# Recurrent block and feed-forward tails reordered, history copied from PSUM, a seventh convolution buffer

## The edit

- The recurrent block has a new order of steps. Casts of chunks 0 and 1 of the next half stand earlier, convolutions 2 and 3 stand ahead of the scans, and output projections move.
- The last three columns of a chunk, its history for the next token block, are copied by ScalarE from PSUM instead of by GpSimd from XB. GpSimd only puts the old history into XB (step "hi").
- There are seven convolution buffers in place of six. To make room, the lambda vectors of the attention move from the constants to a transfer of their own, and one unused mask goes.
- In the last group of each feed-forward the ups run by token block too: four ups and then eight downs of a block, with the norms of the block before between the ups. A norm's squares of chunks 0 to 3 are a step of their own ("sq"). In the first feed-forward, the first three projections and first two convolutions of the recurrent block lie in the last token block.

```diff
...
-            if s == 0:
-                yield ("rg_weights",)
-            for tb in range(NTB):
-                for mo in range(KD):
-                    yield "down", s, gi, mo, tb
-                    if (s, tb, mo) == (0, 2, 3):
-                        yield "n2", 1, 0
-                if s:
-                    for st in norm_behind(OUT_NORM[s], tb):
-                        yield st
-                elif tb == 1:
-                    yield "n1", 1, 0, 7
-                    yield ("setup",)
-                elif tb == 2:
-                    yield "n1", 1, 1, 7
-                    yield "xm", 0, 0
-                    yield "xm", 0, 1
-
-
-def norm_behind(k, tb):
-
-    if tb >= 2:
-        yield "n2", k, tb - 2
-    if tb >= 1:
-        yield "n1", k, tb - 1, 7
+            continue
+        if s == 0:
+            yield ("rg_weights",)
+        k = OUT_NORM[s]
+        for tb in range(NTB):
+            if tb:
+                yield "sq", k, tb - 1
+            yield "up", s, grp[0], tb
+            if (s, tb) == (0, 3):
+                yield "xm", 0, 0, 6
+            yield "up", s, grp[1], tb
+            if tb:
+                yield "n1", k, tb - 1, 7
+            if (s, tb) == (0, 1):
+                yield ("setup",)
+            if tb >= 2:
+                yield "n2", k, tb - 2
+            if (s, tb) == (0, 3):
+                yield "hi", 0, 0
+                yield "xe", 0, 0, 6
+                yield "cv", 0, 0
+                yield "hi", 0, 1
+                yield "xm", 0, 1, 6
+            for m in grp[2:]:
+                yield "up", s, m, tb
+            if (s, tb) == (0, 3):
+                yield "xe", 0, 1, 6
+                yield "cv", 0, 1
+                yield "hi", 0, 2
+                yield "ca", 0, 0
+                yield "ca", 0, 1
+                yield "xm", 0, 2, 6
+                yield "xe", 0, 2, 6
+            for mo in range(KD):
+                yield "down", s, gi, mo, tb
+
+
+def norm1(k, tb, bank=7):
+
+    yield "sq", k, tb
+    yield "n1", k, tb, bank
 
 
 
@@ -192,20 +212,20 @@
-    for c in range(4):
-        yield "xe", 0, c
-        yield "cv", 0, c
-        if c < 2:
-            yield "xm", 0, c + 2
-        yield "ca", 0, c
-        if c == 1:
-            yield "gt", 0, 0
-            yield "gt", 0, 1
-            yield "gb", 0, 0, 6
-            yield "gb", 0, 1, 7
-    yield "n2", 1, 1
-    yield "xm", 1, 0
-    yield "xm", 1, 1
+    yield "gt", 0, 0
+    yield "gt", 0, 1
+    yield "cv", 0, 2
+    yield "hi", 0, 3
+    yield "xm", 0, 3, 6
+    yield "xe", 0, 3, 6
+    yield "ca", 0, 2
+    yield "cv", 0, 3
+    yield "hi", 1, 0
+    yield "ca", 0, 3
+    yield "gb", 0, 0, 6
+    yield "gb", 0, 1, 7
+    yield "xm", 1, 0, 0
+    yield "xm", 1, 1, 1
     for i in range(NHALF):
         j = i + 1
         more = j < NHALF
@@ -216,100 +236,101 @@
             yield "th", i, c
             yield "u", i, c
         if more:
-            yield "xe", j, 0
+            yield "xe", j, 0, 0
             yield "cv", j, 0
+            yield "hi", j, 1
         yield "ge", i, 0, 6
         if i % 2:
             yield "gb", i, 1, 7
         yield "gt", i, 2
         yield "gt", i, 3
         if more:
-            yield "xm", j, 2
+            yield "xm", j, 2, 0
         yield "ge", i, 1, 7
         yield "gb", i, 2, 6
-        if out:
-            yield "om", tb, 0, 7
         for c in range(2, 4):
             yield "th", i, c
             yield "u", i, c
         if more:
-            yield "xe", j, 1
+            yield "xe", j, 1, 1
             yield "cv", j, 1
-            yield "xm", j, 3
+            yield "hi", j, 2
+            yield "xm", j, 3, 1
+            yield "ca", j, 0
+            yield "ca", j, 1
         yield "ge", i, 2, 6
         last = 7 if i % 2 else 6
         yield "gb", i, 3, last
         yield "ge", i, 3, last
         if out:
-            yield "oe", tb, 0, 7
-            yield "om", tb, 1, 7
-            yield "om", tb, 2, 6
-
-        if i in (1, 3):
+            yield "om", tb, 0, 7
+            yield "om", tb, 1, 6
+
+        if i == 0:
+            yield "n2", 1, 1
+        elif i in (1, 3):
             yield "n2", 1, 2 + i // 2
         elif i in (5, 7):
             yield "n2", 2, i // 2 - 2
+        if out:
+            yield "oe", tb, 0, 7
+            yield "om", tb, 2, 7
         yield "ex", i, 0
-        yield "lm", i, 0
         if more:
-            yield "xe", j, 2
-            yield "ca", j, 0
-            yield "ca", j, 1
+            yield "xe", j, 2, 0
+            yield "cv", j, 2
+            yield "hi", j, 3
             yield "gt", j, 0
             yield "gt", j, 1
         if out:
-            yield "oe", tb, 1, 7
-            yield "om", tb, 3, 7
+            for mo in range(1, 3):
+                yield "oe", tb, mo, 7 - mo % 2
+                yield "om", tb, mo + 2, 7 - mo % 2
+        yield "lm", i, 0
         yield "sc", i, 0
         if out:
-            yield "oe", tb, 2, 6
-            yield "om", tb, 4, 6
+            yield "oe", tb, 3, 6
+            yield "om", tb, 5, 6
         yield "sc", i, 1
         if out:
-            yield "oe", tb, 3, 7
-            yield "om", tb, 5, 7
-        if more:
-            yield "cv", j, 2
-        if out:
-            yield "oe", tb, 4, 6
-            yield "om", tb, 6, 6
-            yield "oe", tb, 5, 7
-            yield "om", tb, 7, 7
+            for mo in range(4, 6):
+                yield "oe", tb, mo, 7 - mo % 2
+                yield "om", tb, mo + 2, 7 - mo % 2
         if more:
             yield "ca", j, 2
         yield "hg", i, 0
         yield "hg", i, 1
         yield "ex", i, 1
-        yield "lm", i, 1
-        if i == 0:
-            yield "n1", 1, 2, 7
-        elif i == 1:
-            yield "n1", 1, 3, 7
-        elif i % 2:
-            yield "n1", 2, i // 2 - 1, 7
         if more:
-            yield "xe", j, 3
-        if j + 1 < NHALF:
-            yield "xm", j + 1, 0
-            yield "xm", j + 1, 1
-        yield "sc", i, 2
-        if out:
-            yield "oe", tb, 6, 6
-        yield "sc", i, 3
-        if out:
-            yield "oe", tb, 7, 7
-        if more:
+            yield "xe", j, 3, 1
             yield "cv", j, 3
             yield "ca", j, 3
+            if j + 1 < NHALF:
+                yield "hi", j + 1, 0
+        yield "lm", i, 1
+        if out:
+            yield "oe", tb, 6, 7
+            yield "oe", tb, 7, 6
+        if i == 6:
+            for m in FGROUPS[0]:
+                yield "win", 1, m
+        if i == 1:
+            for st in norm1(1, 3):
+                yield st
+        elif i % 2:
+            for st in norm1(2, i // 2 - 1):
+                yield st
+        if j + 1 < NHALF:
+            yield "xm", j + 1, 0, 0
+            yield "xm", j + 1, 1, 1
+        yield "sc", i, 2
+        yield "sc", i, 3
         yield "hg", i, 2
         yield "hg", i, 3
         if more:
             yield "gb", j, 0, 6
             if i % 2:
                 yield "gb", j, 1, 7
-        if i == 6:
-            for m in FGROUPS[0]:
-                yield "win", 1, m
     yield "up", 1, 0, 0
     yield "up", 1, 1, 0
     for mo in range(KD):
...
@@ -576,7 +600,7 @@
         WRG = view(R2, 40960, BF16, (4, 2, 512))
         WRO = view(R2, 20480, BF16, (KD, D))
         XB = view(R2, 75776, F32, (NB + 4,))
-        XCR = [view(R2, o, F32, (NB,)) for o in (69632, 71680, 73728, 16384, 65536, 67584)]
+        XCR = [view(R2, o, F32, (NB,)) for o in (69632, 71680, 73728, 16384, 65536, 67584, 77888)]
         XCB = [view(R2, o, BF16, (NB,)) for o in (0, 4096)]
         AB = [view(R2, o, F32, (NB,)) for o in (49152, 51200, 53248, 55296)]
         GL = [view(R2, o, F32, (NB,)) for o in (18432, 36864, 38912, 10240)]
...
@@ -735,13 +761,13 @@
                         ins = matmul(PS(bank), WOUT[m % 10][:, mo * 128:(mo + 1) * 128], G[:, j, ts(tb)], j == 0, j == len(grp) - 1)
                     ins.then_inc(*down.up((s, gi, mo, tb)))
                 elif what == "xm":
-                    _, i, c = st
+                    _, i, c, bank = st
                     ch = 4 * (i % 2) + c
                     q.wait_ge(wri_in[0], 0)
                     q.wait_ge(normed, (1, i // 2, "mix_norm0", KD - 1))
-                    fill(c % 2, x_sb, (i, c))
+                    fill(bank, hist_out, (i, c))
                     for kc in range(KD):
-                        ins = matmul(PS(c % 2), WRX[:, kc, ch * 128:(ch + 1) * 128], XN0[:, kc, ts(i // 2)], kc == 0, kc == KD - 1)
+                        ins = matmul(PS(bank), WRX[:, kc, ch * 128:(ch + 1) * 128], XN0[:, kc, ts(i // 2)], kc == 0, kc == KD - 1)
                     ins.then_inc(*x_ps.up((i, c)))
                 elif what == "gb":
                     _, i, c, bank = st
@@ -855,18 +881,18 @@
 
             for st in walk():
                 what = st[0]
-                if what == "n1":
-                    _, k, tb, bank = st
```

(127 more changed lines are left out.)

2 lines of the change are left out of this document (removed).

## The computation

```python
def swiglu_ffn(u, w_in, w_out):
    gate, up = jnp.split(u @ w_in, 2, axis=-1)
    return (jax.nn.silu(gate) * up) @ w_out

def rglru_block(u, w_in, b_in, conv_w, conv_b, gate_w, gate_b, lam, w_out, b_out):
    y = u @ w_in + b_in
    gate_branch, xb = jnp.split(y, 2, axis=-1)
    gate_branch = jax.nn.gelu(gate_branch, approximate=True)
    xb = causal_depthwise_conv(xb, conv_w, conv_b)   # 4 taps
    g = jax.nn.sigmoid(jnp.einsum('bsnc,ncg->bsng', xblk, gate_w) + gate_b)  # xblk: xb in 4 blocks
    log_a = RG_C * gate_a * jax.nn.log_sigmoid(lam)
    a = jnp.exp(log_a)
    b = jnp.sqrt(-jnp.expm1(2.0 * log_a)) * (gate_x * xb)
    _, h = lax.associative_scan(_lin_rec_combine, (a, b), axis=1)
    return (h * gate_branch) @ w_out + b_out
...
for l in range(2):
    h = h + 0.5 * swiglu_ffn(rmsnorm(h, ffn1_norm[l]), ffn1_w_in[l], ffn1_w_out[l])
    u = rmsnorm(h, mix_norm[l])
    h = h + (rglru_block(u, ...) if l == 0 else diff_attn_layer(u, k1, k2, v, ...))
    h = h + 0.5 * swiglu_ffn(rmsnorm(h, ffn2_norm[l]), ffn2_w_in[l], ffn2_w_out[l])
return rmsnorm(h, final_norm)      # x: (8, 2048, 1024), D_FF 2816
```

## Baseline

| | |
|---|---|
| time, median of 3 runs | 3015.65 us (3015.39 to 3120.53) |
| profiled execution | 3016.55 us; span of its slowest core 3014.2 us |
| spans of the 8 cores | 3005.1 to 3014.2 us |
| busy: TensorE, VectorE, ScalarE, GpSimd | 2682.3 (89%), 1389.8 (46%), 916.3 (30%), 374.6 us (12%) |
| idle of TensorE before L694 matmuls | 255.5 us; ended by L1282 on GpSimd: 68.0 us |
| chain that ended last | TensorE 75%, VectorE 11%, ScalarE 5%, issue 4% |

### One profiled run, no edit

How to read it: one execution, slowest core, us unless ns; L and a number is a source line. 1 busy time by engine, 2 the same in 40 slices (tenths; PEclk the granted TensorE clock), 3 DMA queues, 4 the chain that set the end, 5 groups by cost and what they waited for, 6 DMA issues and landing times.

```text
span 3014.2 us, 33970 instructions; the slowest of 8 cores (3005.1 to 3014.2 us)
## 1 busy us (share of the span) xinstructions
PE 2682.3 (89%) x13549; PEld 1212.4 (40%) x13792; DVE 1389.8 (46%) x2325; ACT 916.3 (30%) x1758; POOL 374.6 (12%) x612
## 2 busy tenths in 40 slices
PE   5899999677779999997999999688887889999996
PEld 1344443233234444433444444355544444444442
DVE  1423443677744323455333336655555544442346
ACT  3111012466641110132101113266665663101113
POOL 0110010233321100101000000122111310101000
PEclk8999999888889999999999999799998899999998
DMA  7442272000034432502334304311112700534203
GB/s 158 46 49 21 34 103 36 1 1 1 0 42 52 47 35 28 57 15 27 38 37 47 43 1 139 78 36 21 30 25 67 154 1 1 60 39 49 35 8 112
DMA packets 230877, 133.61 MB, mean 44 GB/s; under 512 B 187840, under 2 KB 197312, under 8 KB 230592
## 3 DMA queue, kind: packets, MB, share of 16 engines
q0 software_dynamic: 200192, 82.85, 23.8%
q1 hardware_dynamic: 30528, 48.59, 5.0%
HBM read 189.08 MB, written 16.78 MB: 68 GB/s over the span
## 4 chain that ended last, share of the span: by engine, by line
PE 75%; DVE 11%; ACT 5%; issue 4%; DMA 2%; POOL 1%; SPq 1%; another core or an unknown queue 1%; DVEq 0%; ACTq 0%; POOLq 0%
PE ps L694 74%; DVE R L1005 6%; ACT R L854 4%; DVE R L1008 3%; DMA R<-ffn_w_in 1%; DVE R L1001 1%; SPq L1350 1%; POOL R L1282 1%; DVE EC L1209 0%; POOL R L1292 0%; DMA R<-diff_w_o 0%; ACT L854 0%; ACT EC L854 0%; DMA R<-R 0%
## 5 line engine op out<-in xcount | busy, mean ns | idle before, releaser
L694 PE MATMUL ps<-R 128*128 128x512 bf16 (+4 forms) x13201 | 2594.1, 355 | 255.5 <-POOL R L1282 68.0
L694 PEld LDWEIGHTS ps<-R 128*128 128x128 bf16 (+1 forms) x13440 | 1183.0, 99 | 1653.7 <-issue 230.4
L854 ACT ACTIVATE R<-ps 128x512 bf16<-128x512 f32 (+6 forms) x1148 | 569.8, 545 | 1782.6 <-PE ps L694 1710.6
L1008 DVE TENSOR_TENSOR R<-R,ps 128x512 bf16<-128x512 f32 x352 | 242.0, 688 | 996.0 <-ACT R L854 996.0
L1005 DVE SCALAR_TENSOR_TENSOR R<-ps,R 128x512 f32<-128x512 f32 x672 | 461.6, 691 | 207.2 <-PE ps L694 202.8
L1005 DVE SCALAR_TENSOR_TENSOR R<-R,EC 128x512 bf16<-128x512 f32 (+2 forms) x480 | 282.2, 645 | 28.5 <-ACT R L854 22.1
L1241 POOL DMA_DIRECT2D R<-ffn_w_in x88 | 110.4, 1277 | 1409.4 <-PE ps L694 1401.6
L854 ACT ACTIVATE R<-R 128x512 bf16<-128x512 f32 (+1 forms) x348 | 191.0, 621 | 127.0 <-PE ps L694 98.2
L1008 DVE TENSOR_TENSOR R<-ps,R 128x512 f32<-128x512 f32 x160 | 103.6, 686 | 146.4 <-PE ps L694 120.4
L1310 POOL TENSOR_TENSOR R<-R,EC 128x128 bf16<-128x128 bf16 x256 | 104.7, 425 | 433.9 <-ACT R L854 431.0
L694 PE MATMUL ps<-R,EC 128*128 128x512 bf16 x220 | 83.8, 431 | 58.4 <-ACT R L854 45.5
(11 more groups left out here) (29 smaller groups left out, 177.0 us busy)
## 6 DMA issues: line engine op xcount, KB each, us to landing
R<-ffn_w_in POOLq DMA_DIRECT2D x88, 512.0 KB, 7.7
R<-ffn_w_out POOLq DMA_DIRECT2D x88, 256.0 KB, 11.7
h_spill<-R SPq DMA_DIRECT2D x4, 2048.0 KB, 8.8
R<-R SPq DMA_DIRECT2D x256, 32.0 KB, 1.9
R<-h_spill SPq DMA_DIRECT2D x4, 2048.0 KB, 19.7
outT<-R SPq DMA_DIRECT2D x4, 2048.0 KB, 7.0
R<-xT SPq DMA_DIRECT2D x3, 2048.0 KB, 30.9
R<-rg_w_in POOLq DMA_DIRECT2D x2, 2048.0 KB, 26.7
```

What stands on the lines that cost most here:

```text
L694: return q.go(e.matmul(out, lhsT, rhs, start=first, stop=final, skip_group_check=shared))
L854: return q.go(e.activation(out, in_, func, bias=bias, scale=scale))
L1008: return q.go(e.tensor_tensor(out, in0, in1, op))
```

## Timing with the edit

Change in run time: -0.92%.

The changed kernel took 2990.04 us against 3018.84 us for the kernel before, a ratio of 0.9908 with a 95% interval of 0.989 to 0.9926: 28 us faster by that ratio, where 62 were forecast, and 2 us above the range. The span of the profiled execution's slowest core fell from 3014.2 to 2986.3 us. Some executions of most kernels here are several per cent longer than the rest; the ratios leave them out.

What follows compares the result with a forecast made beforehand. The prediction took TensorE to bound the kernel nearly everywhere except in the recurrent block. Its terms, 40 + 20 + 8 - 6, summed to 62 us; it forecast 2953 us, 8 times in 10 between 2922 and 2988.

Steps and rivals of the forecast that it cites:

- the cast stands behind the copy: Recurrent block, GpSimd's queue: casts of chunks 0 and 1 wait behind a history copy held by ScalarE; TensorE idles 10.96 us.
- 40 of the 68 us come off the time: Recurrent block: about 50 of 68 us of TensorE's cast waits removed, 10 given back to VectorE waits, 40 gained.
- The prediction's own worst case: Recurrent block: VectorE and ScalarE queues turn cast waits into equal waits; per-block waits in four feed-forwards cost 30 us: 3045 us.
- moving the first half's work is worth 20 us: First-half work moves into the feed-forward tail, where TensorE is busy anyway: 20 us from the waits before 600.
- a higher granted clock gives 8 us: Recurrent block: the granted clock of 0.87 should rise with fewer gaps, giving some 8 us.
- the regrouped tails lose 6 us: Feed-forward last groups: regrouping about neutral, short wait per token block, 5.38 us leaves the final tail; loss of 6 in all.

## Looking back

### Why the prediction was right in direction and wrong in size

**The main cause of the 28 us.** In the old order, GpSimd's copy of the three history columns of chunk 2 stood ahead of the bf16 casts of chunks 0 and 1, and waited for ScalarE. TensorE's gate matmuls waited 68.0 us in all, 11.0 at the longest, for these casts. Exchanging only these steps in the old kernel, casts first, took its time to 0.9951 (0.9929 to 0.9972), 15 us less; two halves of the recurrent block, one token block, went from 75.5 to 70.2 us, and the changed kernel has 69.4. Measured in the traces by the starts of the norm's sums, this exchange gave 14.6 us in the last six halves and 2.2 in the stretch ahead of them, from the first feed-forward's last group on; the whole change gave 18.3 and 8.9. The other 10 us come from the rest of the change. No run takes that rest apart, but it does not come without the seventh convolution buffer: with six, the changed kernel took 0.9963 (0.9949 to 0.9977), no less than the old kernel with the exchange alone.

**That the cast stands behind the copy: right.** Three ways round it (copy on ScalarE, casts moved, the whole new order) brought the cast waits from 68.0 to 10.1, 9.2 and 9.2 us. The Trainium skill ("PSUM — Partial Sum Buffer", section "Engine vs sequencer instructions") says that the queues of ScalarE, VectorE and GpSimd are strictly first in, first out; this trace agrees, with a cast of chunk 0 at 774.29 us that follows a copy held for 7.13 us, while its data were ready by 761.63. One reading was off: the prediction took 761.63 for the end of the second convolution, but it is that of chunk 0. GpSimd's step that waits for chunk 1 began at 765.77, so both casts could have run some 8.5 us earlier, and not 12.7:

```profile
765.77 0.58 POOL L1271 COPY R<-EC 128x3 f32<-128x3 f32 x1 [3.04 <-DVE R L1005]
```

**That 40 of the 68 us come off the time: the step that failed.** The prediction booked the cast waits as nearly additive: 50 of the 68 us removed, 10 given back to VectorE. The cast waits did fall to 9.2 us, but the waits for ScalarE grew from 17.9 to 56.2 us (43.9 + 12.3), by 38, and 30 of these 38 stand at the norm's sums, the matmuls that add up the squares for the next RMSNorm. They come directly behind the gates in TensorE's order. Before, they ran at once, because ScalarE made the squares while TensorE waited for the cast and ran the gates (its run of logs and squares, 10 activations from 774.65, ended at 779.96); now they wait 9 to 11 us themselves. The squares stand in ScalarE's queue behind the exps and logs of the half, which go in turns with VectorE's products. That chain takes about as long after as before: from its table load to the sums 13.4 us (766.84 to 780.24) and 14.1 us (746.22 to 760.31).

```profile
766.84 1.28 ACT L854 ACT_TABLE_LOAD   x1
...
774.65 5.31 ACT L854 ACTIVATE R<-R 128x512 f32<-128x512 f32 x10
```

and in the changed kernel:

```profile
746.22 1.28 ACT L880 ACT_TABLE_LOAD   x1
```

So one wait hid another that ended at most 3.2 us later: 777.05 for the gates and 780.24 for the sums in the kernel before. Removing this wait of 11 us, one in every two halves, gained the changed kernel nothing at its place; the gain came from the rest of the two halves (61.8 to 55.0 us), where cast waits of 6.0 and 0.6 us had stood. In the last six halves 39 us of cast waits went and 18.3 us came off the time. With 16 independent matmuls put ahead of the sums, two halves fell from 69.4 to 66.8 us and the kernel to 0.9883 (0.9862 to 0.9904; the changed kernel's interval, 0.989 to 0.9926, overlaps), so by the trace this wait is real and part of it can be filled. The prediction's own worst case, that in-order queues turn cast waits into other waits, is what happened to some two thirds of them (38 of 59 us), though for a norm's squares and not for convolutions or gates.

**That moving the first half's work is worth 20 us: mis-sized.** The stretch in which it lies became 8.9 us shorter, and not all of that is the moving: the casts exchanged alone in the old kernel took 2.2 us off the same stretch (192.3 to 190.1), and the changed kernel with six buffers, where that work is moved just as well, only 2.6 (189.7). What the moving is worth by itself was not tried. The moved work still waits in the same order on few buffers; between 530 and 615 us TensorE idled 3.42 and 4.79 us for ScalarE, and the first norm in the block then waits 10.52 us. Nor was there as much to win: of TensorE's waits between 515 and 600 us in the kernel before, only 14.3 us (2.22, 4.86, 2.73 and 4.49) were not for a cast, so even with all of these gone the rest of the 20 had to come out of cast waits.

**That a higher granted clock gives 8 us: mis-sized.** The granted clock of the recurrent block (532 to 850 us before, 532 to 824 after) went only from 0.87 to 0.89, and TensorE's busy time there from 220.86 us (893 matmuls) to 216.25 us (894), 4.6 less. These 4.6 us are part of the 18.3 and 8.9 above. TensorE still idles 75.8 of 292 us there, after 97.1 of 318: it became 26 us shorter, 21.4 of them idle time, where the two terms above (40 and 20) had 60.

**That the regrouped tails lose 6 us: about right, and slightly too dark.** They changed by +1.9, 0.0 and -1.9 us in the last three feed-forwards, and with the old tails put back there the kernel took 0.9915 of the time before, against 0.9908. Each token block pays 0.76 us for its last product and 0.34 us for the norm's squares, where the old tails waited for VectorE, 2.14 us at the longest; that these waits balance is read from the traces. What the new tail costs or gives in the first feed-forward was not tried.

**The parts of the change, judged apart.** The copy from PSUM on ScalarE helps the old order by the trace (71.8 against 75.5 us for two halves; the kernel took 0.9957, with an interval that reaches 1.0002) but not the new one: with the copy back on GpSimd the changed kernel measured 0.9896, with two halves in 68.3 us. The two remedies treat the same wait. The seventh buffer has no value by itself that was tried, but the new order depends on it: with six buffers, and the convolution of chunk 2 behind two scans again, the changed kernel took 0.9963.

### What to carry to other kernels

A wait that ends right before another instruction's data become ready hides that second wait: before booking the first as a gain, look in the same queue for the time at which the next few instructions could have started, and book only the difference. When an in-order engine holds a ready operation behind a blocked small copy, exchange the two in the order first; here that alone gave 15 us, more than half of what a rewrite of the order gave.

### What the runs showed of the hardware that was not expected

The tails by token blocks alternate silu with log and exp, so ScalarE loads its tables 56 times in place of 35, and is busy 71.8 instead of 44.9 us with it. That cost no measurable time: with the old tails in three feed-forwards there were 40 loads, and the kernel took 0.9915 of the time before, against 0.9908. ScalarE had room, busy for 37.6 of 120.0 us in the second feed-forward's last group. The Trainium skill ("ScalarE: Activation LUTs", section "What ACT_TABLE_LOAD costs") puts a switch at 1283 ns for the load and about 1380 ns for a drain. The traces agree with the load (mean 1283 ns) but show no drain beside it: all 56 loads together have 14.7 us of idle time ahead of them, and a load started at 712.05 us, 0.02 us after the activation before it ended (711.34 + 0.69), and the next activation began at 713.35, 0.02 us after the load's end.

```profile
711.34 0.69 ACT L880 ACTIVATE R<-ps,EC 128x512 f32<-128x512 f32 x1 [2.77 <-PE ps L720]
712.05 1.28 ACT L880 ACT_TABLE_LOAD   x1
...
713.35 1.52 ACT L880 ACTIVATE R<-R,EC 128x512 f32<-128x512 f32 x2
```
